# Two down projections partly by Strassen's scheme, with the sixth modulation chunk loaded row block by row block

## The diff under test

In both down projections the first pair of output tiles stays plain (units 0 to 2: 8, 8 and 6 row blocks, one output tile in a panel). For each of the other three pairs, row blocks 16 to 21 stay plain (units 3, 8 and 11) and row blocks 0 to 15 become two Strassen units of eight row blocks each, which add into the same banks. The seven forms of weights are made by POOL, ACT and DVE as in the other Strassen stages; the sums of activations for eight groups of row blocks are new work of DVE (`down_parts`, `down_t_sums`) with copies and roundings on ACT, made while PE works on units 0 to 3 and the first Strassen unit. The joins of the seven products are DVE's too (`down_join`, four adds of 128x256 and two of up to 128x512 for a pair). The sixth modulation chunk is loaded in eight row blocks into two slots, and its eight reductions are put between that work. The last plain unit goes by token halves in the second block.

```diff
--- before.py
+++ after.py
+DOWN_PAIRS = 4
+STD_UNITS = {0: (0, 0, KT), 1: (0, KT, KT), 2: (0, 2 * KT, FT - 2 * KT), 3: (1, 2 * KT, FT - 2 * KT),
+             8: (2, 2 * KT, FT - 2 * KT), 11: (3, 2 * KT, FT - 2 * KT)}
+UNITS = 12
+PARTS = [0, 2 * PAIR]
+STRASSEN_UNITS = [u for u in range(UNITS) if u not in STD_UNITS]
+T_ORDER = [("lo", 0), ("lo", 1), ("lo", 2), ("late", 0), ("lo", 3), ("late", 1), ("lo", 4), ("late", 2), ("lo", 5), ("late", 3),
+           ("lo", 6), ("late", 4), ("lo", 7), ("late", 5), ("late", 6), ("late", 7)]
+DOWN_T_BANK = (0, 6, 2, 0, 6, 0, 4, 4)
+DOWN_T_AFTER = (None, None, None, 0, 1, 3, None, 6)
...
+        def down_sums(k):
+
+            bank = DOWN_T_BANK[k]
+            return ps[:, bank:bank + 2, :].rearrange("p s t -> p (s t)")[:, HALF:4 * HALF].rearrange("p (i t) -> p i t", i=3)
...
+            def down_units(f, name):
+
+                for u in range(UNITS):
+                    n = STRASSEN_UNITS.index(u) if u in STRASSEN_UNITS else None
+                    j, k0, blocks = STD_UNITS[u] if n is None else (1 + n // 2, n % 2 * KT, KT)
+                    for s in range(PAIR):
+                        last = u - 2
+                        if u < 2:
+                            pair_free(pair_of(f, FT - 2 + u), s)
+                        elif last in STD_UNITS:
+                            sp.wait_ge(split_done, std_panel(f, last, s) + 1)
                         else:
-                            panel(p, p % RAW, down_source(t[name], q, k), 2)
-                        if f == 0 and q == 0 and k == RAW:
-                            sp.wait_ge(product_done, counted(PRODUCTS, pair_of(0, FT - 1), F4))
-                        if f == 0 and q == 0 and k >= RAW and k < RAW + MOD_SLOTS:
-                            mod_chunk(5, [k - RAW])
+                            pair_free(pair_of(3 + f, STRASSEN_UNITS.index(last)), s)
+                        slot = unit_slot(f, u) + s
+                        m = PAIR * j + s
+                        sp.dma_start(raw[:, slot, 0:blocks * P].rearrange("p (k n) -> p k n", k=blocks),
+                                     view(t[name], FT)[:, k0:k0 + blocks, m * P:(m + 1) * P]).then_inc(raw_loaded[slot], 16)
+                    if f == 0 and u == 1:
+                        sp.wait_ge(product_done, counted(PRODUCTS, pair_of(0, FT - 1), F4))
+                    if f == 0 and u in (1, 2, 7, 9):
+                        for i in range(2):
+                            row = 2 * (1, 2, 7, 9).index(u) + i
+                            if row >= 2:
+                                sp.wait_ge(mod_step, mod_done(5, row - 2))
+                            sp.dma_start(mod_rows[i], w_mod[:, 5, row, :]).then_inc(modw_loaded[i], 16)
...
+            def std_split(f, u, s):
+
+                p, slot, n = std_panel(f, u, s), unit_slot(f, u) + s, STD_UNITS[u][2] * P
+                pool.wait_ge(raw_loaded[slot], unit_loads(f, u))
+                pool.wait_ge(panel_used, p - 1)
+                nc.gpsimd.tensor_tensor(w_hi[:, s, 0:1], raw[:, slot, 0:1], zero[:, :], ADD)
+                nc.gpsimd.tensor_scalar(w_hi[:, s, 1:n], raw[:, slot, 1:n], 1.0, 0.0, MUL, ADD).then_inc(hi_made, 1)
+                pool.wait_ge(hi_made, p + 1)
+                nc.gpsimd.tensor_tensor(w_lo[:, s, 0:n], raw[:, slot, 0:n], f32(w_hi[:, s, 0:n]), SUB).then_inc(split_done, 1)
+
+            def pool_down(f):
+
+                unit = [pair_of(3 + f, n) for n in range(6)]
+
+                def forms(n, more=None):
+                    for form in (F1, F7, F2):
+                        form_lo_of(form, unit[n])
+                    if more is not None:
+                        add5(unit[more])
+                        add7(unit[more])
+                    form_lo_of(F4, unit[n])
+
+                for u in range(3):
+                    for s in range(PAIR):
+                        std_split(f, u, s)
+                std_split(f, 3, 0)
+                add5(unit[0])
+                std_split(f, 3, 1)
+                add7(unit[0])
+                forms(0, 1)
+                forms(1, 2)
+                forms(2, 3)
+                forms(3)
+                pool.wait_ge(product_done, counted(PRODUCTS, unit[3], F6))
+                std_split(f, 8, 0)
+                add5(unit[4])
+                std_split(f, 8, 1)
+                add7(unit[4])
+                forms(4, 5)
+                forms(5)
+                pool.wait_ge(product_done, counted(PRODUCTS, unit[5], F6))
+                std_split(f, 11, 0)
+                std_split(f, 11, 1)
...
-            def down_panel(f, q, k, two, p, order, start=False, stop=False, a0=None):
-
-                pe.wait_ge(split_done, p + 1)
-                if q == 0:
-                    pe.wait_ge(wide_ready[f], k * 2 + 2)
-                for n, (o, c) in enumerate(order):
-                    if q == 0 and start and c == 0:
-                        if o == 0:
-                            pe.wait_ge(conv_step[f], gate_free_at(pair_of(f, FT - 2)))
-                        elif o == 1:
-                            pe.wait_ge(wide_ready[f], FT - 1)
-                        elif o == 2:
-                            pe.wait_ge(form_lo_dve, counted(LO_DVE, pair_of(f, FT - 1), F3))
-                        else:
-                            pe.wait_ge(joined, joined_at(pair_of(f, FT - 1), "u"))
-                    a_hi, a_lo = (w[:, k * 2 + c, :] for w in (wide_hi, wide_lo))
-                    ins = product(ps[:, QUAD * (1 - q) + o, :], *w_block(two, c * QUAD + o), a_hi, a_lo, start and c == 0, stop and c == 1,
-                                  opens=n == 0)
-                    if stop and c == 1:
-                        ins.then_inc(dn_done[f], 1)
-
...
+            def std_tile(f, u, s, out, tokens=slice(0, T), start=True, stop=True, again=False, between=None,
+                         halved=False):
+
+                j, k0, n = STD_UNITS[u]
+                p = std_panel(f, u, s)
+                pe.wait_ge(split_done, p + 1)
+                for b in range(n):
+                    if j == 0:
+                        pe.wait_ge(wide_ready[f], k0 + b + 1)
+                    for i, t_ in enumerate(halves if halved and b == 0 else [tokens]):
+                        o = out[:, t_] if halved and b == 0 else out
+                        ins = product(o, *w_block(s, b), wide_hi[:, k0 + b, t_], wide_lo[:, k0 + b, t_],
+                                      start and b == 0, stop and b == n - 1, opens=b == 0 and i == 0 and not again)
+                    if between and b == between[0]:
+                        between[1]()
+                return ins
+
+            def strassen_unit(f, p):
+
+                j, c = p[1] + 1, p[2]
+                last_up = pair_of(f, FT - 1)
+                for form in PRODUCTS["later"]:
+                    if form in LO_POOL["later"]:
+                        pe.wait_ge(form_lo_pool, counted(LO_POOL, p, form))
+                    else:
+                        pe.wait_ge(form_lo_dve, counted(LO_DVE, p, form))
+                    if c == 0 and j == 1 and form in (F1, F6):
+                        pe.wait_ge(t_ready, t_at(f, "lo", 5 if form == F1 else 4))
+                    elif c == 0 and form in (F1, F6):
+                        pe.wait_ge(joined, down_joined(f, j - 1, "v" if form == F1 else "x"))
+                    elif c == 0 and form in (F2, F4) and j == 2:
+                        pe.wait_ge(t_ready, t_at(f, "lo", 7))
+                        pe.wait_ge(dn_free[f], 1 if form == F2 else 2)
+                    elif c == 0 and form in (F2, F4) and j == 3:
+                        pe.wait_ge(dn_free[f], 3 if form == F2 else 4)
+                    begun = j == 1 and form in (F2, F3, F4)
+                    more = j == 2 and form in (F2, F3, F4)
+                    for k in range(QUAD):
+                        if j == 1 and form in (F6, F7, F4):
+                            pe.wait_ge(t_ready, t_at(f, "lo", c * QUAD + k))
+                        elif j == 1 and form == F5:
+                            pe.wait_ge(t_ready, t_at(f, "late", c * QUAD + k))
+                        sl = slice(k * P, (k + 1) * P)
+                        ins = product(down_out(form, p), form_hi(form, p)[:, sl], form_lo(form, p)[:, sl], *down_moving(form, p, k),
+                                      c == 0 and k == 0 and form in (F1, F6, F2, F4) and not begun, c == 1 and k == QUAD - 1 and form in (F7, F5, F3, F4) and not more)
+                    ins.then_inc(product_done, 1)
+
+            def down_strassen(f):
+
+                for u in range(3):
+                    for s in range(PAIR):
+                        if u == 0:
+                            if s == 0:
+                                pe.wait_ge(conv_step[f], gate_free_at(pair_of(f, FT - 2)))
+                            else:
+                                pe.wait_ge(wide_ready[f], FT - 1)
```

(256 more changed lines are left out.)

407 lines of the change are left out of this document (275 added, 132 removed).

## What the kernel has to compute

```python
def conv_ffn(h, w_up, w_conv, b_conv, w_down):          # first block
    g, v = jnp.split(h @ w_up, 2, axis=-1)
    g = depthwise_conv_seq(g, w_conv, b_conv)
    return (jax.nn.silu(g) * v) @ w_down

sh1, sc1, gt1, sh2, sc2, gt2 = ada_params(c, w_mod[i], b_mod[i])   # six chunks of silu(c) @ w_mod + b_mod
...
h_lat = h_lat + gt2 * conv_ffn(modulate(h_lat, g_norm_ffn[i], sh2, sc2),
                               w_ffn_up[i], w_ffn_conv[i], b_ffn_conv[i], w_ffn_down[i])
return rms_norm(h_lat, g_final)

# second block, at its end
h2 = rmsnorm(x, g_ffn[l])
x = x + (jax.nn.silu(h2 @ w_ff_gate[l]) * (h2 @ w_ff_up[l])) @ w_ff_down[l]
return rmsnorm(x, g_final)
```

## Where the time went without the edit

| what | value |
|---|---|
| time, median of 3 runs (lowest to highest) | 1532.28 us (1531.96 to 1532.83) |
| time of the profiled execution | 1532.8 us |
| its span | 1531.0 us |
| mean granted clock of TensorE | 0.997 |
| PE busy | 1505.6 us (98%), 8968 matmuls |
| PEld busy | 1342.5 us (88%) |
| VectorE (DVE) busy | 941.7 us (62%) |
| ScalarE (ACT) busy | 560.1 us (37%) |
| GpSimd (POOL) busy | 1006.7 us (66%) |
| HBM traffic | 112 GB/s over the span |

### One profiled run, no edit

How to read it: one execution, slowest core, us unless ns; L and a number is a source line. 1 busy time by engine, 2 the same in 40 slices (tenths; PEclk the granted TensorE clock), 3 DMA queues, 4 the chain that set the end, 5 groups by cost and what they waited for, 6 DMA issues and landing times.

```text
span 1531.0 us, 25810 instructions
## 1 busy us (share of the span) xinstructions
PE 1505.6 (98%) x8968; PEld 1342.5 (88%) x8968; DVE 941.7 (62%) x1424; ACT 560.1 (37%) x998; POOL 1006.7 (66%) x795
## 2 busy tenths in 40 slices
PE   7999999999999999999999999999999999999997
PEld 6998999998887899988888888888888999999886
DVE  7877787863428477787254665556467788774013
ACT  6543566640113455612032122222335565552001
POOL 4735877766666777766566576576467777776664
PEclk9999999999999999999999999999999999999999
DMA  9942333344333333433323232232232343333231
GB/s 369 403 154 74 103 100 96 110 156 155 99 106 90 96 98 111 123 89 88 98 70 95 73 92 82 80 96 82 68 97 83 100 120 97 107 98 110 96 98 55
DMA packets 218142, 172.81 MB, mean 113 GB/s; under 512 B 5216, under 2 KB 191968, under 8 KB 218080
## 3 DMA queue, kind: packets, MB, share of 16 engines
q1 hardware_dynamic: 218080, 171.98, 35.9%
HBM read 169.86 MB, written 2.10 MB: 112 GB/s over the span
## 4 chain that ended last, share of the span: by engine, by line
PE 62%; issue 2%; POOL 2%; DVE 2%; ACT 0%; DMA 0%; POOLq 0%; DVEq 0%; ACTq 0%
PE ps L923 20%; PE ps L926 20%; PE ps L927 20%; POOL tmp L817 1%; POOL w_lo L835 0%; POOL tmp L826 0%; DMA raw<-in_w_ff_up 0%; POOL rope_r L835 0%; PE ps L1355 0%; POOL w_lo L803 0%; ACT wide_hi L1420 0%; POOL w_hi L801 0%; DVE ps L2262 0%; DVE ps L2247 0%; DVE tmp L2244 0%
## 5 line engine op out<-in xcount | busy, mean ns | idle before, releaser
L803 POOL TENSOR_TENSOR w_lo<-raw,w_hi 128x1024 fp32r<-128x1024 f32 x144 | 358.2, 2487 | 12.0
L923 PE MATMUL ps<-act_hi,w_hi 128*128 128x256 f32 (+1 forms) x888 | 300.5, 338 | 2.9 <-ACT gates L1664 1.3
L926 PE MATMUL ps<-act_hi,w_lo 128*128 128x256 f32 (+1 forms) x888 | 297.2, 335 | 0.0
L927 PE MATMUL ps<-act_lo,w_hi 128*128 128x256 f32 (+1 forms) x888 | 297.0, 334 | 0.0
L923 PE MATMUL ps<-wide_hi,w_hi 128*128 128x512 f32 (+2 forms) x736 | 271.7, 369 | 1.0 <-POOL w_lo L803 0.6
L926 PE MATMUL ps<-wide_hi,w_lo 128*128 128x512 f32 (+2 forms) x736 | 271.1, 368 | 0.0
L927 PE MATMUL ps<-wide_lo,w_hi 128*128 128x512 f32 (+2 forms) x736 | 271.0, 368 | 0.0
L800 POOL TENSOR_TENSOR w_hi<-raw,zero 128x1 fp32r<-128x1 f32 x144 | 36.0, 250 | 319.5 <-PE ps L923 318.4
L923 PEld LDWEIGHTS ps<-act_hi,w_hi 128*128 128x128 f32 x888 | 169.3, 191 | 23.2 <-issue 3.2
L926 PEld LDWEIGHTS ps<-act_hi,w_lo 128*128 128x128 f32 x888 | 169.4, 191 | 17.7 <-issue 1.4
L927 PEld LDWEIGHTS ps<-act_lo,w_hi 128*128 128x128 f32 x888 | 169.4, 191 | 16.7
(11 more groups left out here) (282 smaller groups left out, 3476.5 us busy)
## 6 DMA issues: line engine op xcount, KB each, us to landing
raw<-in_w_in SPq DMA_DIRECT2D x88, 512.0 KB, 3.9
gates<-in_w_mod_t SPq DMA_DIRECT2D x20, 1024.0 KB, 10.6
raw<-in_w_ffn_up SPq DMA_DIRECT2D x40, 512.0 KB, 3.8
raw<-in_w_ffn_down SPq DMA_DIRECT2D x22, 512.0 KB, 3.3
raw<-in_w_ff_gate SPq DMA_DIRECT2D x22, 512.0 KB, 3.8
raw<-in_w_ff_up SPq DMA_DIRECT2D x22, 512.0 KB, 3.8
raw<-in_w_ff_down SPq DMA_DIRECT2D x22, 512.0 KB, 3.4
raw<-in_w_r_out SPq DMA_DIRECT2D x16, 512.0 KB, 3.5
```

The costliest lines, as they stand in the source:

```text
L803: nc.gpsimd.tensor_tensor(w_lo[:, two, :], raw[:, slot, :], f32(w_hi[:, two, :]), SUB).then_inc(split_done, 1)
L923: ins = mm(o, w, a, start=start, stop=False)
L926: mm(o, wl, a, start=False, stop=False)
L927: return mm(o, w, al, start=False, stop=stop)
```

## On the chip

Run time went up by 1.2%.

The changed kernel takes 1551.15 us (median of 4 runs, 1550.79 to 1551.46) against 1532.38 us before: 18.8 us slower, ratio 1.0122 with a 95% interval of 1.011 to 1.0135. The profiled execution has a span of 1549.7 us against 1531.0 us. The forecast was 1527.5 us, range 1522.8 to 1533.5.

The account below looks back on a forecast made before the run. The prediction took PE to bound both down projections. From 1532.3 us it subtracted 9.6 us of PE work and added 5 us of waits, giving 1527.7 us; it predicted 1527.5 us, range 1522.8 to 1533.5.

Parts of the forecast that it names:

- The gain on PE: Both down projections: 84 matmuls of 256 tokens replace 48 of 512, saving 0.8 us for each of 12 units, 9.6 us.
- The 15.7 us: Both down projections: the saving that one eighth of the products suggests; the prediction took 9.6 us instead.
- The size of the waits: Down projections, around the first two Strassen units: PE waits about 2 us in the second block, 3 us in the first.
- two of eight modulation rows: First block's down projection, before plain units 0 to 3 end: DVE also has two modulation rows of 1.4 us each.
- The stage behind: After the down projections: the tail stays as it is, with no cost added.
- The strongest way to the other side: Sums, roundings, bank turns take 6.5 us a group; PE waits 10 us or more per block; about 1543 us; slower: 0.12.

## Afterwards

### Why the prediction was wrong

**The main cause.** DVE's results came last in the first block's down projection, and for a part of the second's, so PE waited for them. DVE's busy time in the first rose from 40.7 us of 119.9 to 111.2 us of 132.7; from its first activation sum to the end of PE's third wait it was busy for 59.2 of 66.7 us. Without the sixth chunk the kernel takes 1540.6 us instead of 1551.2, and with the loads kept but the reductions left out 1541.1: about 10.5 us are the chunk's reductions on DVE. With most of the activation sums left out as well it takes 1528.2 us: another 12.4 us are PE's waiting for those sums and what stands behind them, and the half clock that follows. The kernel that is then left is 4.3 us faster than before: 10.5 + 12.4 - 4.3 = 18.6 us of the 18.8.

**The gain on PE was right.** The forecast was that 84 matmuls of 256 tokens at 0.12 us replace 48 of 512 at 0.227 us, 0.8 us for each of 12 units, 9.6 us in all. By the same paces a down projection would take 114.9 us of PE; with DVE relieved the two took 115.4 and 117.3 us, where they had taken 119.6 and 120.7. (The 15.7 us that the forecast set beside it for one eighth of the products is 16.4 us by its own 10.9 us a unit; nothing rests on it.) The kernel as a whole then was 4.3 us faster than before and not 9.6. Its two down projections gained 7.6 us, and the stretch between them took 949.6 us instead of 945.6, with 4.1 us of waiting and the half clock around it at its start; 1.1 us of waiting for GpSimd stood at the second block's last plain unit.

**The size of the waits was the step that failed.** The forecast gave PE 2 us of waiting in the second block and 3 us in the first, around the first two units, and nothing in the later ones. The second block had 1.01 + 1.23 + 2.03 + 1.12 us, 5.4 us, and its stretch was 3.4 us longer than before instead of 4.8 - 2 = 2.8 us shorter. The first had 5.5 + 1.4 + 3.4 + 0.3 + 1.7 us, 12.3 us, of which 5.4 us lie in later units, and another 4.0 us behind its end. Four things were missing or too small:

1. *Only two of eight modulation rows were counted, and at 1.4 us.* All eight lie in the down projection, with their reductions between the forms and joins that PE waits for. Together they kept DVE busy for 20.0 us, 2.5 us a row. Before, the reductions of a chunk took 1.27 to 1.34 us each with one input in PSUM, at a time when DVE had nothing to do that PE waited for. After, both inputs lie in SBUF and a row is two operations, of which the longer took from 1.14 to 2.80 us and the shorter from 0.35 to 1.26 us. At their shortest (1.14 + 0.35 us) the eight rows would be some 12 us; the other 8 us came beside operations of GpSimd.
2. *DVE operations with two SBUF inputs were held up beside GpSimd's.* The reduction that took 2.80 us began at 355.60 us, GpSimd's subtraction at 355.62 us for 1.84 us: 1.84 + 1.14 us is the 2.8 us to within 0.2; the four reductions of this size that were well under way before GpSimd began its next operation took 1.14 us. Three low parts of 128x256, 0.41 us each at their shortest, took 4.09 us in the second block and 4.11 us in the first beside four operations of GpSimd. The Trainium skill says in "SBUF — State Buffer", section "SBUF: two separate sides", that such an operation of VectorE and one of GpSimd take turns at a shared pair of ports, the later one waiting for the whole of the earlier. The trace agrees in the durations; by the records this reduction began 0.02 us ahead of the subtraction, and it was the one that waited. No run took this holding up away by itself, so how much of the loss is DVE's own work and how much its waiting for GpSimd stays open.
3. *The half clock.* Behind the waits of 5.5, 3.4 and 4.0 us in the first block and the cluster of three waits in the second, matmuls start 0.43 us apart instead of 0.227 (or 0.213 instead of 0.12 for 256 tokens), at 1.2 GHz, for some microseconds. Adding up what the starts are late outside the waits gives 6.4 us in the first block with the start of the mix stage and 2.4 us in the second: about 8.8 us that no wait shows and that the forecast did not have. "TensorE: Matmul & The Clock Gate" of the Trainium skill, section "What's actually happening", has this as the rule: the clock is throttled by default, and activity releases it. The half clock does not follow each time: with the reductions left out, and with the plain part of the mix stage's late output row added earlier, the second block had the same cluster of waits and full clock behind it.
4. *The stage behind was taken as unchanged.* Before, PE went from the last down matmul to the first mix matmul in 0.23 us. Now the first mix tile needs a bank that DVE frees last, behind joins, residuals and low parts: 4.4 us, and as much with the chunk and most of the sums left out. Five of these low parts took 6.3 us, two of them 1.54 and 2.86 us beside GpSimd's operations where 0.73 us is their shortest. With the freeing moved ahead of the low parts the wait became one of 5.3 us for a low part, and the kernel took 1553.8 us.

**The likely suspect was not the cause.** The longest wait of PE, 5.5 us, ends with weights whose load stood in the DMA queue behind a modulation row, which stood behind a reduction. With those two rows loaded later, the wait was gone and the kernel took 1552.2 us, the same stretch 132.6 us: PE waited 3.2, 0.5, 0.4 and 2.0 us in the units that follow. Two chains ended close together, and undoing one shows the other.

**The strongest way to the other side was named, with a mechanism that was there only in part.** It put 10 us of waiting into each block through sums that wait for ScalarE's roundings, 6.5 us a group, and give 1543 us. The first groups of sums ran at 4.2 us each with no such wait. Later DVE did stand for ScalarE, 0.64 and 2.25 us in each block, the second time some 6 us before a wait of PE (1.4 us in the first block, 2.0 us in the second). With most of the sums left out the 2.25 us were still there and PE's wait in the first block was 0.3 us, so they do not make PE wait by themselves; the sums' own time on DVE has to come on top.

### What to carry to other kernels

An engine that is idle beside PE is a budget, but one with dates: list everything that moves into the stretch, in its queue's order, and compare the sum with PE's time up to each point at which PE needs a result. The totals do not show it. In the first block DVE had 111 us of work beside 115 us of PE, in the second 82 us beside the same, and PE waited in both; in the second DVE was busy for 44.8 of the 49.6 us between its first sum and the end of PE's third wait, and had room only behind that. When a gain on PE is 0.8 us in 10.9 us, a few waits of 2 to 5 us take it away, and the longer ones can be followed by half clock. Before mending the longest wait, leave out each of the loads on the waiting engine in turn: that showed 10.5 us for the reductions, 12.4 us for the sums and nothing for the loads, where the list of waits pointed at the loads.

### What the runs showed of the hardware

- At full clock a matmul of 256 tokens starts every 0.12 us and one of 512 every 0.227 us, 13.3 ns above the 106.7 and 213.3 ns of 2.4 GHz for both; at half clock 0.213 and 0.427 us, with nothing above 1.2 GHz. "TensorE: Matmul & The Clock Gate", section "Wait — 56ns, not 53.3ns?", of the Trainium skill gives about 2.5 ns on top at full clock; here the rows decide, and it is 13.3 ns.
- A reduction over 1024 values took 1.27 to 1.34 us with one input in PSUM in all 44 cases before, 40 of them beside a GpSimd instruction; over 896 values with both in SBUF it took 1.14 to 2.80 us.
- The same three waits of PE in the second block (1.0, 1.2 and 2.0 us) had 3.5 us at half clock behind them in the change's trace and none with the reductions left out in the first block; the down projection took 124.1 us with it and 122.6 us without.
